# A coarser order of work for the three mixers of the second block

## The edit

Two places for dense work are taken out of each value of A2 (after the turn, after the pair), and two out of each pair of B2 and C2 (after the first turn, after the pair). In B2 and C2 the turn of the next values now stands before the pair. The dense work is the same and is spread over the places that are left; nothing else is changed.

```diff
@@ -364,9 +364,7 @@
             for v in mine:
                 if v < 15:
                     yield ("turn", v + 1)
-                    yield None
                     yield ("pair", v + 3)
-                    yield None
                 if v == mine[-1]:
                     yield from values_turned()
                 yield ("value", v)
@@ -377,14 +375,12 @@
         for v in mine[::2]:
             p = v // 2 + 8
             yield ("turn", v)
-            yield None
             yield ("turn", v + 1)
             yield None
+            if v == mine[-2]:
+                yield from values_turned()
             if p + 2 < PAIRS:
                 yield ("pair", p + 2)
-                yield None
-            if v == mine[-2]:
-                yield from values_turned()
             yield ("both", p)
             yield None
             if v == mine[0]:
```

## What the kernel has to compute

```python
def token_mixer(xn, w_in, ..., w_branch, w_gate, w_out, lam_init):
    proj = xn @ w_in
    pa, pb, pc = jnp.split(proj, [A_COLS, A_COLS + B_COLS], axis=-1)
...
    ya = diff_attention(qa, ka, va, lam, lam_init, subln_g, t5_table[:, :A_HEADS_2])
...
    yb = neighborhood_attention(qb, kb, vb, rpb)
...
    yc = window_gqa(qc, kc, vc, sink, t5_table[:, A_HEADS_2:])

    merged = (jax.nn.sigmoid(xn @ w_gate[0]) * (ya @ w_branch[0])
              + jax.nn.sigmoid(xn @ w_gate[1]) * (yb @ w_branch[1])
              + jax.nn.sigmoid(xn @ w_gate[2]) * (yc @ w_branch[2]))
    return merged @ w_out

# the core of diff_attention; the other two have one map per head, their own
# bias, and see fewer keys
        s = jnp.einsum("bqhmd,bkhmd->bhmqk", qb, k).astype(jnp.float32) * scale
        s = s + t5_bias(table, kpos[None, :] - qpos[:, None])[None, :, None]
        p = jax.nn.softmax(s, axis=-1)
        a = p[:, :, 0] - lam * p[:, :, 1]
        return jnp.einsum("bhqk,bkhe->bqhe", a.astype(v.dtype), v)
```

## Baseline

| | |
|---|---|
| median of 3 runs (lowest, highest) | 2309.58 us (2308.83, 2315.37) |
| the profiled execution, its span | 2314.37 us, 2312.2 us |
| TensorE matmul busy | 2223.5 us, 96% |
| VectorE busy | 1256.2 us, 54% |
| ScalarE busy | 902.9 us, 39% |
| GpSimd busy | 234.4 us, 10% |
| mean granted clock of TensorE | 0.986 of full speed |
| the chain that ended last | TensorE 64%, issue 19%, VectorE 4%, ScalarE 2% |

### One profiled run, no edit

The page is one execution under the profiler, slowest core; times in us unless marked ns, Lnnn a source line. Parts: engine busy times, 40 slices in busy tenths (PEclk is TensorE's granted clock), DMA queues, the critical chain, the costliest instruction groups (busy, mean ns, idle before and its releaser), DMA issues.

```text
span 2312.2 us, 36243 instructions
## 1 busy us (share of the span) xinstructions
PE 2223.5 (96%) x12432; PEld 1807.8 (78%) x12432; DVE 1256.2 (54%) x2674; ACT 902.9 (39%) x1805; POOL 234.4 (10%) x199
## 2 busy tenths in 40 slices
PE   6999999989999999999999799999999999999998
PEld 4567766767888889999999677777776777888887
DVE  5878877457745755543443554544445555443442
ACT  3465444444423444322232344443444434322333
POOL 0100034420000012000001000112100041000001
PEclk7999999999999999999999899999999999999999
DMA  3111211234443342233333122234333233333332
GB/s 99 47 38 38 65 42 51 59 106 138 142 135 90 96 147 82 87 119 93 90 101 104 57 80 81 77 101 106 92 83 99 80 91 91 96 102 89 91 108 74
DMA packets 400423, 205.90 MB, mean 89 GB/s; under 512 B 68988, under 2 KB 393960, under 8 KB 400316
## 3 DMA queue, kind: packets, MB, share of 16 engines
q1 hardware_dynamic: 399397, 204.09, 30.9%
q10 hardware_dynamic: 919, 0.43, 0.1%
HBM read 202.21 MB, written 14.80 MB: 94 GB/s over the span
## 4 chain that ended last, share of the span: by engine, by line
PE 64%; issue 19%; DVE 4%; ACT 2%; POOL 1%; DMA 0%; SPq 0%; POOLq 0%; DVEq 0%; ACTq 0%
PE acc L1145 34%; PE acc L1431 15%; PE acc L1191 5%; PE sco L1466 2%; PE acc L1530 2%; PE acc L1526 1%; PE sco L1233 1%; DVE w_lo L2204 1%; PE sco L1506 1%; POOL vT L1078 1%; PE acc L1280 1%; PE acc L1506 0%; PE sco L1486 0%; POOL merged L1125 0%; PE acc L1267 0%
## 5 line engine op out<-in xcount | busy, mean ns | idle before, releaser
L1658 ACT ACTIVATE w_hi<-raw 128x512 fp32r<-128x512 f32 (+3 forms) x658 | 372.9, 614 | 694.2 <-PE acc L1145 657.5
L2204 DVE TENSOR_TENSOR w_lo<-raw,w_hi 128x512 fp32r<-128x512 f32 (+3 forms) x658 | 427.4, 689 | 143.4 <-ACT w_hi L1658 140.4
L1145 PE MATMUL acc<-xn_hi,w_hi 128*128 128x512 f32 (+1 forms) x1408 | 419.9, 339 | 2.1 <-DVE qbuf L2739 2.1
L1145 PE MATMUL acc<-xn_lo,w_hi 128*128 128x512 f32 (+1 forms) x1408 | 421.1, 340 | 0.0
L1145 PE MATMUL acc<-xn_hi,w_lo 128*128 128x512 f32 (+1 forms) x1408 | 420.6, 340 | 0.0
L1145 PE MATMUL acc<-hid_hi,w_hi 128*128 128x512 f32 (+1 forms) x832 | 260.7, 348 | 11.0 <-DVE hid_lo L2681 11.0
L1145 PEld LDWEIGHTS acc<-xn_hi,w_hi 128*128 128x128 f32 x1408 | 242.3, 188 | 35.7 <-DVE qbuf L2739 3.0
L1145 PEld LDWEIGHTS acc<-xn_hi,w_lo 128*128 128x128 f32 x1408 | 241.8, 188 | 29.9
L1145 PEld LDWEIGHTS acc<-xn_lo,w_hi 128*128 128x128 f32 x1408 | 240.6, 188 | 31.2 <-issue 0.5
L1145 PE MATMUL acc<-hid_lo,w_hi 128*128 128x512 f32 (+1 forms) x832 | 262.4, 350 | 0.0
L1145 PE MATMUL acc<-hid_hi,w_lo 128*128 128x512 f32 (+1 forms) x832 | 261.3, 348 | 0.0
(11 more groups left out here) (387 smaller groups left out, 3063.8 us busy)
## 6 DMA issues: line engine op xcount, KB each, us to landing
raw<-in_w_ffn_in SPq DMA_DIRECT2D x176, 256.0 KB, 3.0
raw<-in_w_in SPq DMA_DIRECT2D x118, 256.0 KB, 3.1
raw<-in_w_up SPq DMA_DIRECT2D x88, 256.0 KB, 3.0
raw<-in_w_ffn_out SPq DMA_DIRECT2D x32, 384.0 KB, 3.3
raw<-in_w_gate SPq DMA_DIRECT2D x48, 256.0 KB, 3.1
raw<-in_w_ffn_out SPq DMA_DIRECT2D x32, 320.0 KB, 3.7
raw<-in_w_out SPq DMA_DIRECT2D x32, 256.0 KB, 3.0
bias<-grids_dram SPq DMA_DIRECT2D x64, 128.0 KB, 2.9
```

Source lines behind the costliest of these rows:

```text
L1145: mm = pe.matmul(acc[0:m, 2 * slot + b, 0:size], w[slot][:, t, 0:m], x[:, place(t), c:c + size], start=(t == 0 and w is w_hi and x is xh), ...
L1658: act.activation(w_hi[slot][:, a:b, :], raw[slot][:, a:b, :], ACT.Copy).then_inc(S[f"hi_ready{slot}"], parts)
L2204: dve.tensor_tensor(w_lo[slot][:, a:b, :], raw[slot][:, a:b, :], w_hi[slot][:, a:b, :].bitcast(F32), ALU.subtract).then_inc(S[f"split{slot ...
```

## Forecast, written ahead of the run

The prediction took TensorE to bound the mixers and summed -11 (switches) - 4 (scaling wait) + 6 (meta copy) + 2 (weights) = -7 us, so 2302.6 us. It predicted 2302 us, with a range of 2289 to 2316 us.

## On the chip

About level: a run takes 0.49% more time than it did.

| | before | after |
|---|---|---|
| median (lowest, highest), 6 runs each | 2312.05 us (2308.83, 2315.37) | 2323.39 us (2320.88, 2326.43) |
| ratio, 95% interval | 1 | 1.0049 (1.0034 to 1.0064) |
| profiled execution, its span | 2314.37 us, 2312.2 us | 2320.97 us, 2318.8 us |
| TensorE matmul busy | 2223.5 us | 2223.4 us |
| mean granted clock | 0.986 | 0.983 |

The change makes the kernel slower, by 11.3 us between the medians. All times here are of executions in the usual state; one execution of an experiment, the old order with three places less, took 3300.78 us at a mean clock of 0.616 and is left out of its row.

The account below looks back on a forecast made before the run.

Parts of the forecast that it names:

- TensorE bounds the mixers, so only idle time and slow steps count: In the mixers TensorE is busy 529.2 of 555 us; winnable are at most about 26 us idle and slower switch steps.
- 92 places less are worth 11 us, 0.12 us each: In A2, B2 and C2, 92 places removed save switches between dense and attention work on TensorE: 11 us less.
- The wait for the scaling of outputs falls by 4 us: Before the four turns of outputs TensorE waits 6.0 us for VectorE's scaling; the doubled dense piece ahead removes 4 us.
- The pair waits for the copy of the meta columns, 6 us: In A2 the pair directly behind the turn waits for the copy out of PSUM, 15 times: 6 us more.
- Weights run out more often, 2 us: Longer dense pieces let an item's weights run out more often before the next split: 2 us more.
- The strongest way to end slower: Bunched splits and drains make TensorE wait about 0.3 us at some 90 places: about 2320 us; slower by over 0.3%: 0.22.

## Looking back

### Why the prediction was wrong

Forecast was 2302 us, a small gain; measured was 2323.39 us, a loss of 0.49% (0.34 to 0.64). The main cause is that in A2 the transposes of the next values (the vturns) were put right behind the scores of a pair. They wait until VectorE has scored that pair, and VectorE does a split of weights first: three waits of 4.34 us, 13.0 us where there had been 2.1, each with a stretch at half clock behind it (2.6 us where it was read off). With only these three events moved ahead of their pair, with the place behind each, and all else of the change kept, the kernel took 2304.84 us, 18.6 us less, and was faster than before (0.9966, 0.9953 to 0.9978). With only VectorE's split put behind the scoring at the three spots, and the order kept, it took 2311.93 us, 1.0003 of the kernel before.

Point by point:

- **TensorE bounds the mixers, so only idle time and slow steps count.** Right. From the first scores to the first branch product (the A2 part), which took 18.7 us more, its idle time grew by 11.5 us and its busy time by about 7 us. From there on (B2 and C2) idle time fell by about 2 us and busy time by about 9 us.
- **92 places less are worth 11 us, 0.12 us each.** The mechanism held, the size was somewhat too large, and a term of like size stood unseen beside it. The change in B2 and C2 alone, with 62 of the 92 places, took 0.47% (0.30 to 0.63) off, 10.9 us, but this is not all switches. From the first branch product to the last its trace has 336.8 us, against 347.7 us in an old-order trace at full clock there, less 2.7 us of work that had moved out: 8.2 us won. TensorE's idle time there fell from 10.7 to 8.4 us: 5.1 us less at five vturns, which in the old order had waited behind a pair and now stand ahead of it, against 3.2 us more for the low part of the weights. That leaves about 6 us for the steps at 62 places, somewhat under 0.1 us each, or an estimate of 9 us for all 92. No run took the places out alone.
- **The wait for the scaling of outputs falls by 4 us.** Wrong in sign: it went from 4.5 to 8.9 us (the 6.0 us that the forecast started from are the wait in the weight loads). The forecast counted the dense piece ahead of the transposes of a head's outputs (it doubled to 6 tiles) and not what VectorE now has in that time. Pair and value stand together, so VectorE scores two units, copies the outputs, mixes the next maps and only then scales, and TensorE, through with the piece, waits 3.0 us for the last of it.
- **The pair waits for the copy of the meta columns, 6 us.** The mechanism is there, the size was too large: 2.8 us in the weight loads ahead of the scores (1.6 and 1.2). Most of the copy is covered by the four transposes.
- **Weights run out more often, 2 us.** The mechanism held, the size was too small: the matmuls' waits for the low part of the weights went from 1.5 to 4.8 us, 3.3 us more.
- **Left out altogether: what the vturn waits for.** This is the step that failed. The list of added waits asked of the pair what it needs, and not of the event that now follows the pair. The diff moves the vturn ahead of the pair in B2 and C2, and there the change does not wait at one of them; in A2 it leaves it behind the pair and takes the cover away. The term was missing with both signs: 10.9 us more waiting in A2, 5.1 us less in B2 and C2. The change in A2 alone cost 0.92% (0.69 to 1.15).
- **Half clock was not in the sum.** The clock of the A2 part fell from 0.99 to 0.94 of 247 us. An estimate from these two is 0.05 times 247, about 12 us, part of which falls in the idle time itself.
- **The strongest way to end slower** was given about 2320 us, close to the time measured (27 us lost against 15 won on 2309.6 gives 2321.6), but by some 90 small waits of 0.3 us. It was six large ones, so it was by luck that the number came close.

What the parts add up to in A2: of the 18.7 us more, 10.9 us are waits at the vturns and 5.2 us waits at the three transposes of outputs that grew. Idle time grew by 11.5 us in all, so some 4.6 us of smaller waits went. The 7 us of longer busy time are half clock less what 30 places fewer save; no run separates these two, and what the clock costs was read from traces, not tried by itself.

That the split blocks the scoring is the order of VectorE's own list. The Trainium skill, page "PSUM — Partial Sum Buffer", section "Engine vs sequencer instructions", calls the queues of ScalarE, VectorE and GpSimd "strict FIFO"; the trace agrees for VectorE, which at one of the three spots stood idle for 2.73 us before the split although the scores were complete for the last 1.3 us of it.

### What to carry to other kernels

When work is regrouped, walk the new list once for each engine and ask of every event what the one now directly before it has set going: a wait that a dense piece used to cover (here for VectorE's scoring) is bare as soon as the piece goes, even if most pieces got longer. Look also at what else stands in the producer's list between the request and the answer; the split there made 4.34 us out of 1.95. And place single events by hand: three events in the wrong place cost more (18.6 us) than 92 switches saved (an estimate of 9 us).

### What the runs showed of the hardware

- **A wait of TensorE is followed by half clock, but not each time.** After waits of 4.34 us the granted clock of the surrounding 15 us was 0.89, 0.77 and 0.77. After 1.95 us it was 1.00, 0.89, 0.89 in one kernel and 0.89, 1.00, 1.00 in another; after 2.97 us it was 0.89 three times in the change and 1.00, 0.77, 0.89 in the kernel with the vturns moved. In the kernel before it was 0.77 around a wait of 1.62 us. So a wait can cost more than its length, by an amount that varies from spot to spot with the same wait. Steps of 512 columns were 0.43 us at the lower level and 0.23 us at the upper one. The Trainium skill, page "TensorE: Matmul & The Clock Gate", section "What's actually happening", has the clock at 1.2 GHz when idle and 2.4 GHz when busy; the two step lengths, 0.43 and 0.23 us, are near that ratio.
- **A switch between dense work and attention work costs about 0.1 us each way on TensorE** (0.33 us from the last dense step to the first score and 0.35 us for the first dense step behind the scores, against 0.24 us inside a piece). Over 62 places taken out in B2 and C2 the traces leave somewhat under 0.1 us a place, about half of this way out and back. Scores and value products that stand directly together show less: with the change in B2 and C2 alone, scores started at 1550.80 us and the value products behind them at 1552.07, 1.27 us later, the same time that the scores take ahead of a dense piece (1388.78 to 1390.05 in the kernel before), and the first step of the value products took 0.16 us against 0.11 us for the next ones.
